# Up projection of a ConvFFN: silu one tile late on ScalarE, gated product one tile late on GpSimd

## The diff under test

The silu of a tile is issued on ScalarE during the next tile, between or behind that tile's middle taps. The gated product moves from VectorE to GpSimd, also one tile later. P tiles get a pair of buffers of their own (512 columns), and S tiles keep the two pairs of 1024 columns. The matmuls of both halves of the down projection wait for the products one channel block at a time instead of for all of them first. Since GpSimd now has products in its queue beside the weight loads, a last pass over the steps puts each load right behind the step that reads its ring slot last.

```diff
@@ stage_d (planning)
+                        u.more['gate'] = late.pop() if late else None
                         self.step('up', u)
+                        late.append(u)
+                        if u.more['gate'] is not None:
+                            self.step('gate', u.more['gate'])
                 if todo:
                     self.mod(l + 1, todo.pop(0))
+            self.step('silu', late[0])
+            self.step('gate', late.pop())
@@ build
-        return self.steps
+        return self.loads_early(self.steps)
+
+    def loads_early(self, steps):
+
+        place = {}
+        for n, s in enumerate(steps):
+            if s[0] in ('mod', 'proj', 'up', 'dn', 'out'):
...
+                place[name, key] = n
+        behind = defaultdict(list)
+        for s in steps:
+            if s[0] == 'load':
+                behind[place[s[1].vacated] if s[1].vacated is not None else -1].append(s)
+        out = list(behind[-1])
+        for n, s in enumerate(steps):
+            if s[0] != 'load':
+                out.append(s)
+            out.extend(behind.get(n, ()))
+        return out
@@ buffers
+        ta_p, tg_p = carve(512, F32), carve(512, F32)
...
+        def up_bufs(u):
+            return (ta_p, tg_p) if u.sgn == 'P' else (ta[u.n // 2 % 2], tg[u.n // 2 % 2])
@@ TensorE, down projection (second half; the first half likewise)
-                        for k in range(nk):
-                            w.wait_ge(*at('gated', ('up', l, u.sgn, HALF_PAIRS[0] + k)))
...
                     for k in range(nk):
+                        if which == 2:
+                            w.wait_ge(*at('gated', ('up', l, u.sgn, HALF_PAIRS[0] + k)))
                         i = pe.matmul(ps[:, u.slot, :], ...
@@ ScalarE, up
-                    if u.n > 1:
-                        w.wait_ge(*at('gated', ups[u.n - 2].key))
+                    ba, bg = up_bufs(u)
+                    before = u.n - (2 if u.sgn == 'P' else 4)
+                    if before >= 0:
+                        w.wait_ge(*at('gated', ups[before].key))
                     w.wait_ge(*at('kv_out', l))
                     w.wait_ge(*at('up_mm', ('a',) + u.key))
-                    act.activation(ta[b][:, 0:n], srcs[0], AF.Identity, ...
+                    act.activation(ba[:, 0:n], srcs[0], AF.Identity, ...
+                    if u.sgn == 'S' and u.more['gate'] is not None:
+                        silu(u.more['gate'])
                     w.wait_ge(*at('up_mm', u.key))
-                    act.activation(tg[b][:, 0:n], srcs[1], AF.Identity, ...
-                    w.wait_ge(*at('conv_g', u.key))
-                    act.activation(tg[b][:, 0:n], tg[b][:, 0:n], AF.Silu).then_inc(*up('silu', u.key))
+                    act.activation(bg[:, 0:n], srcs[1], AF.Identity, ...
+                    if u.sgn == 'P' and u.more['gate'] is not None:
+                        silu(u.more['gate'])
@@ VectorE, up
-                    w.wait_ge(*at('silu', u.key))
-                    w.wait_ge(*at('conv_a', u.key))
-                    dve.tensor_tensor(out=mT[:, u.more['jm'], c0:c0 + n], in0=ta[b][:, 0:n], in1=tg[b][:, 0:n], op=ALU.mult).then_inc(*up('gated', u.key))
@@ GpSimd
+                elif s[0] == 'gate':
...
+                    w.wait_ge(*at('silu', u.key))
+                    w.wait_ge(*at('conv_a', u.key))
+                    pool.tensor_tensor(out=mT[:, u.more['jm'], c0:c0 + n], in0=ba[:, 0:n], in1=bg[:, 0:n], op=ALU.mult).then_inc(*up('gated', u.key))
```

More of the change, by code:

```diff
@@ L286, in stage_d @@
         j0 = 0
+        late = []
         for hf in range(2):
@@ L348, in build @@
             self.stage_d(l)
-        return self.steps
+        return self.loads_early(self.steps)
[3 more added lines that the diff above has]
+            if s[0] in ('mod', 'proj', 'up', 'dn', 'out'):
+                u = s[1]
+                name = {'mod': 'mod_mm', 'proj': 'proj', 'up': 'up_mm', 'dn': 'dn_mm', 'out': 'out_mm'}[s[0]]
+                key = {'mod': (u.l, u.c), 'out': (u.l, u.more.get('which'), u.more.get('tb'), u.c)}.get(s[0], u.key)
+                place[name, key] = n
[9 more added lines that the diff above has]
+        return out
 class Marks:
@@ L706, in tensor_program @@
                     w.wait_ge(*at('ring_in%d' % u.load.slot, u.load.key))
-                    for k in range(nk):
-                        w.wait_ge(*at('gated', ('up', l, u.sgn, k)))
                     wv = ring[u.load.slot][:, 0:nk * 256].rearrange("p (a b) -> p a b", a=nk)
                     d2 = u.c % 2
-                    seg_matmuls(u, u.slot, u.sgn, [wv[:, k, d2 * 128:(d2 + 1) * 128] for k in range(nk)], lambda k, a, b: mT[:, k, a:b], None, up('dn_mm', u.key))
+                    seg_matmuls(u, u.slot, u.sgn, [wv[:, k, d2 * 128:(d2 + 1) * 128] for k in range(nk)], lambda k, a, b: mT[:, k, a:b],
+                                lambda tb, k: ('gated', ('up', l, u.sgn, k)), up('dn_mm', u.key))
                 elif s[0] == 'store':
@@ L722, in scalar_program, with silu @@
             w = Waits(act)
+            def silu(u):
+                bg = up_bufs(u)[1][:, 0:_seg(u.sgn)[1]]
+                w.wait_ge(*at('conv_g', u.key))
+                act.activation(bg, bg, AF.Silu).then_inc(*up('silu', u.key))
             for s in steps:
@@ L840, in scalar_program @@
                     u = s[1]
-                    l, j, b = u.l, u.c, u.n % 2
+                    l, j = u.l, u.c
                     _, n, nseq, _, _ = _seg(u.sgn)
                     srcs = ((ps[:, 2 * u.slot, :], ps[:, 2 * u.slot + 1, :]) if u.sgn == 'P' else (slot2(u.slot), slot2(u.slot2)))
-                    if u.n > 1:
-                        w.wait_ge(*at('gated', ups[u.n - 2].key))
+                    ba, bg = up_bufs(u)
+                    before = u.n - (2 if u.sgn == 'P' else 4)
+                    if before >= 0:
+                        w.wait_ge(*at('gated', ups[before].key))
                     w.wait_ge(*at('kv_out', l))
@@ L848, in scalar_program @@
                     cw, cb = V_CW + (l * 3 + 1) * 44 + j, V_CB + l * 44 + j
-                    act.activation(ta[b][:, 0:n], srcs[0], AF.Identity, bias=vec(cb), scale=vec(cw)).then_inc(*up('mid_a', u.key))
+                    act.activation(ba[:, 0:n], srcs[0], AF.Identity, bias=vec(cb), scale=vec(cw)).then_inc(*up('mid_a', u.key))
+                    if u.sgn == 'S' and u.more['gate'] is not None:
+                        silu(u.more['gate'])
                     w.wait_ge(*at('up_mm', u.key))
-                    act.activation(tg[b][:, 0:n], srcs[1], AF.Identity, bias=vec(cb + 22), scale=vec(cw + 22)).then_inc(*up('mid_g', u.key))
-                    w.wait_ge(*at('conv_g', u.key))
-                    act.activation(tg[b][:, 0:n], tg[b][:, 0:n], AF.Silu).then_inc(*up('silu', u.key))
+                    act.activation(bg[:, 0:n], srcs[1], AF.Identity, bias=vec(cb + 22), scale=vec(cw + 22)).then_inc(*up('mid_g', u.key))
+                    if u.sgn == 'P' and u.more['gate'] is not None:
+                        silu(u.more['gate'])
+                elif s[0] == 'silu':
+                    silu(s[1])
                 elif s[0] == 'store':
@@ L1053, in vector_program @@
                     u = s[1]
-                    l, j, b = u.l, u.c, u.n % 2
+                    l, j = u.l, u.c
                     c0, n, nseq, L, _ = _seg(u.sgn)
+                    ba, bg = up_bufs(u)
                     srcs = ((ps[:, 2 * u.slot, :], ps[:, 2 * u.slot + 1, :]) if u.sgn == 'P' else (slot2(u.slot), slot2(u.slot2)))
-                    for src, buf, ch, name, mid in ((srcs[0], ta[b], j, 'conv_a', 'mid_a'), (srcs[1], tg[b], 22 + j, 'conv_g', 'mid_g')):
+                    for src, buf, ch, name, mid in ((srcs[0], ba, j, 'conv_a', 'mid_a'), (srcs[1], bg, 22 + j, 'conv_g', 'mid_g')):
                         sv = src.rearrange("p (a b) -> p a b", a=nseq)
@@ L1087, in gpsimd_program @@
                     pool.dma_start(out=wpool[l % 2][:], in_=w_pool[l].rearrange("g c d -> c g d")).then_inc(*up('wpool_in%d' % (l % 2), l, by=16))
+                elif s[0] == 'gate':
+                    u = s[1]
+                    c0, n, _, _, _ = _seg(u.sgn)
+                    ba, bg = up_bufs(u)
+                    w.wait_ge(*at('silu', u.key))
+                    w.wait_ge(*at('conv_a', u.key))
+                    pool.tensor_tensor(out=mT[:, u.more['jm'], c0:c0 + n], in0=ba[:, 0:n], in1=bg[:, 0:n], op=ALU.mult).then_inc(*up('gated', u.key))
                 if s[0] != 'load':
```

## What the kernel has to compute

```python
def _conv_ffn(h, w_up, conv_w, conv_b, w_down):   # h: (B, T, 1024), w_up: (1024, 2 * 2816)
    T = h.shape[1]
    u = h @ w_up
    up = jnp.pad(u, ((0, 0), (1, 1), (0, 0)))
    u = up[:, :T] * conv_w[0] + up[:, 1:T + 1] * conv_w[1] + up[:, 2:] * conv_w[2] + conv_b
    a, g = jnp.split(u, 2, axis=-1)
    return (jax.nn.silu(g) * a) @ w_down
```

## Baseline

| | |
|---|---|
| time, median of 3 (lowest, highest) | 3231.5 us (3219.58, 3231.74) |
| the profiled execution's own time | 3228.04 us |
| its span, slowest core (all cores) | 3226.5 us (3177.8 to 3226.5) |
| mean granted TensorE clock, slowest core | 0.883 |
| TensorE matmul busy | 2633.6 us, 82% of the span |
| VectorE busy | 1860.7 us, 58% |
| ScalarE busy | 1321.3 us, 41% |
| GpSimd busy | 199.1 us, 6% |

### Its profile

How to read it: one execution, slowest core, us unless ns; L and a number is a source line. 1 busy time by engine, 2 the same in 40 slices (tenths; PEclk the granted TensorE clock), 3 DMA queues, 4 the chain that set the end, 5 groups by cost and what they waited for, 6 DMA issues and landing times.

```text
span 3226.5 us, 35267 instructions; the slowest of 8 cores (3177.8 to 3226.5 us)
## 1 busy us (share of the span) xinstructions
PE 2633.6 (82%) x12033; PEld 1068.5 (33%) x12033; DVE 1860.7 (58%) x2386; ACT 1321.3 (41%) x1777; POOL 199.1 (6%) x234
## 2 busy tenths in 40 slices
PE   2679888897778978899677987889868897888965
PEld 2331233343232224444223123434423322333423
DVE  0344477637565467736575547773756646773654
ACT  1325554213634564403452546330454356431345
POOL 1010001001000000000100000000100000000000
PEclk8785889998888789999889678999989879999988
DMA  9742035457013015536411103554611301223201
GB/s 166 115 65 26 1 53 85 67 80 85 4 27 46 1 27 79 74 55 88 48 30 18 28 1 52 80 72 66 81 20 30 46 1 27 38 35 40 40 1 79
DMA packets 243446, 159.12 MB, mean 49 GB/s; under 512 B 39624, under 2 KB 239816, under 8 KB 243272
## 3 DMA queue, kind: packets, MB, share of 16 engines
q0 software_dynamic: 231264, 139.25, 32.2%
q1 hardware_dynamic: 12008, 17.63, 1.9%
HBM read 287.70 MB, written 8.39 MB: 92 GB/s over the span
## 4 chain that ended last, share of the span: by engine, by line
PE 35%; DVE 32%; issue 15%; ACT 14%; DMA 2%; DVEq 1%; ACTq 0%; SPq 0%
PE ps L524 13%; DVE U L1062 11%; PE ps L669 6%; DVE U L1064 6%; PE ps L643 4%; PE ps L626 4%; ACT U L849 4%; ACT U L853 2%; DVE xT L1042 2%; DVE xT L1045 2%; PE ps L609 2%; DVE xT L1027 2%; ACT ysq L813 1%; ACT ybf L812 1%; DMA U<-vecpack 1%
## 5 line engine op out<-in xcount | busy, mean ns | idle before, releaser
L524 PE MATMUL ps<-hT,ring 128*128 128x512 bf16 x3680 | 876.5, 395 | 121.9 <-DVE U L1064 41.0
L524 PEld LDWEIGHTS ps<-hT,ring 128*128 128x128 bf16 x3680 | 362.7, 100 | 622.6 <-issue 243.6
L853 ACT ACTIVATE U<-U 128x512 f32<-128x512 f32 (+1 forms) x176 | 148.4, 843 | 648.3 <-DVE U L1064 648.3
L1062 DVE SCALAR_TENSOR_TENSOR U<-ps,vecs,U 128x510 f32<-128x510 f32 (+1 forms) x352 | 355.1, 1009 | 48.2 <-ACT U L849 48.2
L1064 DVE SCALAR_TENSOR_TENSOR U<-ps,vecs,U 128x510 f32<-128x510 f32 (+1 forms) x352 | 357.4, 1015 | 37.0 <-DVE U L1062 0.5
L669 PE MATMUL ps<-U,ring 128*128 128x512 bf16 x1152 | 308.5, 410 | 54.4 <-issue 52.6
L524 PE MATMUL ps<-U,ring 128*128 128x512 bf16 x1344 | 309.0, 395 | 28.5 <-DVE U L1067 28.5
L849 ACT ACTIVATE U<-ps,vecs 128x512 f32<-128x512 f32 (+1 forms) x176 | 171.6, 975 | 308.2 <-PE ps L694 308.2
L1067 DVE TENSOR_TENSOR U<-U 128x512 bf16<-128x512 f32 (+1 forms) x176 | 168.7, 959 | 203.9 <-ACT U L853 203.9
L1027 DVE SCALAR_TENSOR_TENSOR xT<-ps,coef,xT 128x512 f32<-128x512 f32 x192 | 143.7, 749 | 231.4 <-PE ps L669 230.7
L793 ACT ACTIVATE U<-ps 128x1024 bf16<-128x1024 f32 (+1 forms) x208 | 190.0, 922 | 171.0 <-PE ps L626 168.3
(11 more groups left out here) (122 smaller groups left out, 2544.1 us busy)
## 6 DMA issues: line engine op xcount, KB each, us to landing
ring<-w_mod POOLq DMA_DIRECT2D x48, 1024.0 KB, 8.8
ring<-w_up POOLq DMA_DIRECT2D x88, 512.0 KB, 10.7
ring<-w_down POOLq DMA_DIRECT2D x16, 896.0 KB, 9.0
ring<-w_down POOLq DMA_DIRECT2D x8, 1024.0 KB, 9.3
U<-x_in SPq DMA_DIRECT2D x12, 512.0 KB, 3.7
y<-U SPq DMA_DIRECT2D x12, 512.0 KB, 2.7
ring<-w_in POOLq DMA_DIRECT2D x32, 128.0 KB, 8.8
ring<-w_in POOLq DMA_DIRECT2D x4, 1024.0 KB, 9.8
```

Of the source, the lines that this page charges most:

```text
L524: i = pe.matmul(ps[:, 2 * slot + h, :], lhs[k], rhs(k, c0 + h * 512, c0 + (h + 1) * 512), start=k == 0, stop=k == nk - 1)
L853: act.activation(tg[b][:, 0:n], tg[b][:, 0:n], AF.Silu).then_inc(*up('silu', u.key))
L1062: dve.scalar_tensor_tensor(out=tv[:, :, 1:L], in0=sv[:, :, 0:L - 1], scalar=vec(c_prev), in1=tv[:, :, 1:L], op0=ALU.mult, op1=ALU.add).the ...
```

## Expected

VectorE was taken to pace the up projection, with TensorE the limit after the change. Waits of 132 us plus 43 us of slow clock, less 15 us, gave 160 us off 3231.5 us: about 3070 us, range 3025 to 3150 us.

## On the chip

Run time went down by 7.6%.

The kernel takes 2979.34 us after the change (median of 4 runs, 2977.3 to 2987.97), against 3231.5 us: a ratio of 0.9236 of the means, with a 95% interval of 0.9203 to 0.9269. Executions in which the cores of a die ran at a lower granted clock than the others and took some per cent longer (one of four of the kernel before, 3353.38 us, and some of most experiments) are left out of the times and ratios of this document. The prediction was 3070 us, with a range of 3025 to 3150 us. The direction was right, and the gain of 252 us was 1.6 times the 160 us forecast.

The account below looks back on a forecast made before the run.

Parts of the forecast that it names:

- the order of the queues: Up projection: the product queues on VectorE behind a silu that waits for the conv, idling VectorE 2.3 us a pair.
- VectorE's work and its wait together: Up projection, per channel pair: VectorE works 10.0 us and waits 2.3 us for the silu, over 12 us.
- TensorE would set the pace: Up projection: VectorE drops to 8.1 us a pair, below the 10.6 us of TensorE's 48 matmuls, so TensorE becomes the limit.
- GpSimd's price: Product on GpSimd: fits even at five times VectorE's 1.9 us a pair, 9.6 us; over seven times, kernel near 3345 us.
- together 132 us: TensorE's waits falling away: 41.0 + 62.5 us for the conv, 28.5 us for the down projection's last product.
- The clock's term: Matmuls at the slow clock behind 24 of TensorE's waits: some 43 us saved as those waits go.
- waits that stay or are new: At the stage's borders: 15 us taken off the gain for remaining or new waits.

## Looking back

### Why the prediction was right in direction and too small

**The main cause is the order of the queues, as argued.** Before the change VectorE spent 203.9 us waiting for the silu with the product at the head of its queue. With the silu and the product one tile late and the product still on VectorE, that wait was 4.9 us, and the up projection with the first down projection took 1333.3 us instead of 1497.7 us on the slowest core: 164 of the 221 us that the whole change brings there (1276.3 us). With the product on GpSimd at once and the silu not late, these stages took 1415.9 us, 82 us less than before. The two overlap, as either one lets TensorE run closer to its own pace. Both runs keep the rest of the change, of which the wait per channel was worth 24.7 us beside the full change. Taken out of the full change one at a time, the later place costs 140 us and GpSimd 57 us. The prediction had named VectorE's work and its wait together, and did not say that the wait is the larger part.

**That TensorE would set the pace was right.** The taps alone are 8.1 us for a pair of channels on VectorE, below the 10.6 us of TensorE's 48 matmuls, and TensorE's waits for them in the up projection fell from 103.5 us to none. The first 14 pairs of layer 0 take 157.4 / 14 = 11.2 us each, the next layer's modulation included, instead of 13.3 us.

**GpSimd's price was no danger.** The product takes 319.9 us there against 168.7 us on VectorE, 1.90 times as much and 3.6 us a pair, where up to five times had been allowed. The Trainium skill, in "GPSIMD Engine Reference", section 4.1 (Engine selection), says that a two-input elementwise operation is about twice as slow on GpSimd as on VectorE; the trace agrees (1.90). Nor did GpSimd slow VectorE's taps, which mean 1013 and 1016 ns beside it and 1009 and 1015 ns before. The Trainium skill, in "SBUF — State Buffer", section "Who interferes with whom", says that a VectorE instruction with at most one SBUF input, outside its two-port modes, does not contend with GpSimd; the taps read one tile from PSUM and one from SBUF, besides a column of factors, and the trace agrees.

**The step that failed is the sum of what falls off the path, "together 132 us".** The prediction added up TensorE's waits for the taps (41.0 + 62.5 us) and for the last product of the first half (28.5 us). These were right: they fell by 131 us. But one wait of the same kind was left out, and it gave 36.8 us more. The page before has it ahead of the second down projection, put down to "issue", which names no engine:

```profile
L669 PE MATMUL ps<-U,ring 128*128 128x512 bf16 x1152 | 308.5, 410 | 54.4 <-issue 52.6
```

The timeline before the change, layer 0, shows what TensorE waited for (556 is the last modulation block, 1062 and 1064 are outer taps, 853 the silu, 1067 the product):

```profile
790.46 0.94 PE L556 MATMUL ps<-scT,ring 128*128 128x2 bf16 x32
...
795.33 1.28 DVE L1062 SCALAR_TENSOR_TENSOR U<-ps,vecs,U 128x1023 f32<-128x1023 f32 x1 [0.33 <-ACT U L849]
...
799.29 1.28 DVE L1064 SCALAR_TENSOR_TENSOR U<-ps,vecs,U 128x1023 f32<-128x1023 f32 x1
800.95 1.06 ACT L853 ACTIVATE U<-U 128x1024 f32<-128x1024 f32 x1 [4.62 <-DVE U L1064]
802.17 1.23 DVE L1067 TENSOR_TENSOR U<-U 128x1024 bf16<-128x1024 f32 x1 [1.60 <-ACT U L853]
803.31 0.22 DVE L883 TENSOR_TENSOR modsT<-ps,vecs 128x4 f32<-128x4 f32 x2
...
804.67 5.85 PE L669 MATMUL ps<-U,ring 128*128 128x512 bf16 x16 [13.27 <-issue]
```

The first matmul takes a PSUM bank that the last modulation block had, and VectorE frees that bank with an add (line 883). The add stands in VectorE's queue behind the taps of the last tile, which VectorE begins only 3.9 us after TensorE's last matmul, and then behind the last silu and product, another 2.7 us. So TensorE stood still for 13.27 us here, and about as long in two more layers; the last layer has no modulation, and there it waits 12.7 us for the taps themselves. After the change (1105 and 1107 are the outer taps, 925 the add) TensorE's last matmul of the half ends at 746.13 us, and VectorE has by then begun the tile's taps, at 743.30:

```profile
748.15 1.28 DVE L1107 SCALAR_TENSOR_TENSOR U<-ps,vecs,U 128x1023 f32<-128x1023 f32 x1
749.34 0.22 DVE L925 TENSOR_TENSOR modsT<-ps,vecs 128x4 f32<-128x4 f32 x2
...
749.93 5.81 PE L700 MATMUL ps<-U,ring 128*128 128x512 bf16 x16 [3.80 <-DVE modsT L925]
```

The wait is 3.80 us in each of the three layers, 11.4 us in all, and 4.4 us for the taps in the last: 15.8 us instead of 52.6 us, the gain of 36.8 us that no term of the sum had. Of the 9.5 us in layer 0 some 6 us come from VectorE no longer running behind with the taps, and under 3 us from the silu and the product no longer standing ahead of the add. The runs with half of the change agree: with the product on GpSimd at once this wait was still 9.5 to 10.1 us in each of the three layers, with the product late on VectorE 6.7 to 7.1 us.

**The clock's term was a little small and in the wrong place.** 43 us had been allowed for matmuls at the lower clock behind 24 waits for the taps; 53.5 us of TensorE's busy time came back, some 35 us in the up projection and 18 us in the first down projection. Not every wait for the taps was followed by the lower clock: before the change, in layer 0, the eight matmuls behind a wait of 2.83 us took 3.16 us, and those behind one of 2.25 us took 1.89 us, the full rate. The first down projection had not been counted at all: in layer 0 it took 80.1 us at a granted clock of 0.94 before and 73.3 us at 1.00 after, when its waits for the products were gone.

**15 us had been taken off for waits that stay or are new, and the sum did not need them off.** The 15.8 us ahead of the second down projection are what stays, and that wait had not been in the sum to begin with. In these stages of the slowest cores the account closes: 103.5 us (taps) + 27.5 us (last product of the first half) + 36.8 us (ahead of the second down projection) + 53.5 us (clock) = 221.3 us, of 221.4 us.

**The remainder comes mostly from a stage that the change does not touch.** Over the eight cores the mean span fell by 241 us (3201.6 to 2960.7): 218 us in the up projection and first down projection, and 24 us in attention, 394.9 to 370.9 us, where the instructions are the same and the granted clock was higher. The changed kernel run once more had 377.3 us there, and three altered kernels had 350.8, 362.0 and 390.7 us. So these 24 us can't be credited to the change; why the clock there differs, no run isolates, and this part stays open.

### What to carry to other kernels

Where an engine's queue holds an operation that waits for another engine's answer to its own last result, put that operation one tile later before giving it to another engine: here the later place without the other engine brought 164 us of 221 us, the other engine without the later place 82 us, each with the smaller parts of the change. Moving it without the delay can leave the wait where the next tile begins: here VectorE then waited 345.2 us for ScalarE's middle taps, which stood behind the silu. And a wait that the page puts down to "issue" (52.6 us here) belongs in the sum as well: look in the kernel's plan for who had the buffer last, and in the timeline for everything that stands in front of its release.

### What the runs showed of the hardware

The same attention instructions take quite different times with the granted clock, on one core from layer to layer. The windows view before the change, layers 0 and 1 (length, then the busy time of TensorE's matmuls, its weight loads, VectorE and ScalarE; 0.59 and 0.71 are the granted clock):

```profile
232.00:344.10 112.10, 107.41 (x268) 20.45 (x268) 56.50 (x36) 61.04 (x76) 0.00 (x0) 0.59 0.26 32
1010.60:1110.20 99.60, 92.71 (x268) 19.36 (x268) 56.42 (x36) 60.34 (x76) 0.00 (x0) 0.71 0.10 15
```

and after it, layer 3:

```profile
2379.70:2465.20 85.50, 76.65 (x268) 18.36 (x268) 56.42 (x36) 59.48 (x76) 0.00 (x0) 0.88 0.04 6
```

VectorE and ScalarE are busy for the same time to within 2 us, while TensorE's busy time goes from 76.65 to 107.41 us, so the stage swings by 26.6 us with no change in its code; in the changed kernel's profiled core alone it took 112.1 us in layer 0 and 85.5 us in layer 3. With four layers this is enough to blur differences of a per cent between kernels, and the lengths of the changed stages are then the better evidence. In the first down projection after the change, on the other hand, TensorE held the full clock (a granted 1.00, 2.4 GHz) for 73.3 us without a gap on the profiled core in layer 0, and that stage of layer 0 took 73.3 us on all eight cores.
